# K and V of the first eight halo tiles ahead of the halo loop, with the loads in that order

### What does this kernel compute?

```python
u = x @ w_in   # -> q_a, k_a, v_a, q_r, k_r, v_r, g_r, 512 columns each
# attention: three branches (window, dilation) = (128,1), (512,4), (2048,16),
#            keys and values of up to 2048 tokens before the query
# retention, chunks of 128 tokens, gamma_h = 1 - 2**(-5-h), rotary on q and k:
new_state = exp(lg * C) * state + einsum('bkhd,bkhv->bhdv', k_dec, v)
mix = concat(o_att, y_ret) @ w_out
x1  = LN1(alpha * x + mix)
y   = LN2(alpha * x1 + relu(x1 @ w_up)**2 @ w_down)
```

### Which lines change?

The sixteen units of K and V of near tiles 0 to 7 stand at the head of the list, ahead of the halo loop, with their squares and norm sums; those tiles keep only `kr` and `vr` in the loop. GpSimd's queue loads columns 1 with x 0 to 3, columns 2, the two identity and selector constants, x 4 to 7, columns 4 and 5, then three far tiles. The sync engine loads only the ones table (`vtab`) at once, with a semaphore of its own, and issues cos/sin rows and the other constants after columns 1 are in. V of the 16 near tiles is staged in four buffers: the two of before, and two that own tiles use later (`v_f2`).

```diff
 def first_plan():
-        if m >= 0 and m % 4 == 0:
+        if m < 8:
+            halo_units.append([("kr", p), ("vr", p)])
+            continue
+        if m % 4 == 0:
             todo += [("kT", m // 4, c) for c in range(4)]
-        if m >= 0:
-            todo.append(("v", m))
+        todo.append(("v", m))
         halo_units.append(todo + [("kr", p), ("vr", p)])
...
+    head_units = [[("kT", g, c) for c in range(4)] + [("v", 4 * g + k) for k in range(4)] for g in range(2)]
...
+    v_halo = v_st + [f.bitcast(BF16)[:, 0:VROW] for f in v_f2]
+    def v_stage(m):
+        return v_halo[m % 4] if m < 16 else v_st[m % 2]
...
     first = []
+    for g in range(2):
+        us = [("unit", u) for u in head_units[g]]
+        first += us[0:4] + ([("norm", ("kT", 0))] if g else []) + [("squares", ("kT", g))] + us[4:8]
+    first.append(("norm", ("kT", 1)))
...
-            if q == 0:
+            if q == 0 and g >= 2:
                 todo.append(("squares", ("kT", g)))
-            if q == 1:
+            if q == 1 and g >= 2:
                 todo.append(("norm", ("kT", g)))
...
 def sp_first(e):
-        consts = [(vtab, c_vtab), (kdec, c_kdec), (identf, c_ident), ...
+        consts = [(kdec, c_kdec), (identf, c_ident), ...
+        e.dma_start(out=vtab, in_=c_vtab).then_inc(s_vtab, 16)
+        e.wait_ge(s_winj[1], 64)
         cs_in(e, 0)
...
 def act_read(e, u):      # and the same in pool_combine
-            if m >= 2:
-                e.wait_ge(s_vw[m % 2], 16 * (m // 2))
-            va = v_st[m % 2].rearrange("p (h d) -> p h d", h=8)
+            v_slot_free(e, m)
+            va = v_stage(m).rearrange("p (h d) -> p h d", h=8)
...
 def dve_first(e, own):
-        e.wait_ge(s_const, 96)
         for what, x in first:
...
+        e.wait_ge(s_const, 80)
...
 def pool_first(e, own):
         for q in range(4):
             load_cols(1, q)
             load_x(q)
+        for q in range(4):
+            load_cols(2, q)
         e.dma_start(out=identb, in_=c_ident).then_inc(s_identb, 16)
         e.dma_start(out=hsel, in_=c_hsel).then_inc(s_identb, 16)
-        for j in (2, 4, 5):
+        for k in range(4):
+            load_x(4 + k)
+        for j in (4, 5):
             for q in range(4):
                 load_cols(j, q)
-        for k in range(4):
-            load_x(4 + k)
-            if k < 3:
-                load_far(k)
-        e.wait_ge(s_const, 96)
+        for k in range(3):
+            load_far(k)
+        e.wait_ge(s_vtab, 16)
         for what, x in first:
             if what == "unit":
+                if x == ("kr", 0):
+                    e.wait_ge(s_const, 80)
                 pool_combine(e, x)
```

More of the change, by code:

```diff
@@ L85, in first_plan @@
     last = {}
-    for u in sum(halo_units, []) + sum(group_units, []) + samp_units + sum(own_units, []):
+    for u in sum(head_units, []) + sum(halo_units, []) + sum(group_units, []) + samp_units + sum(own_units, []):
         place[u] = len(place)
@@ L96, in first_plan @@
         dve_after[u] = nd
-    return tiles, first_head, halo_units, group_units, samp_units, own_units, place, bank, before, act_after, dve_after
+    return tiles, first_head, head_units, halo_units, group_units, samp_units, own_units, place, bank, before, act_after, dve_after
 COL = {"q": 0, "qT": 0, "k": 1, "kT": 1, "v": 2, "sv": 2, "qr": 3, "kr": 4, "vr": 5, "gate": 6}
@@ L352, in build @@
     s_Sb = sem("state_bf16")
-    s_vw = [sem("v_stored%d" % i) for i in range(2)]
+    s_vw = [sem("v_stored%d" % i) for i in range(4)]
+    s_vtab = sem("vtab_in")
     s_vpo = [sem("vp_stored%d" % i) for i in range(2)]
@@ L374, in build @@
     c_pool = sem("pool_own_order")
-    (tiles, h0s, halo_units, group_units, samp_units, own_units,
+    (tiles, h0s, head_units, halo_units, group_units, samp_units, own_units,
      place, bank, unit_before, act_after, dve_after) = first_plan()
@@ L402, in build, with v_slot, v_slot_free @@
         rot_after[p] = total
+    def v_slot(m):
+        return m % 4 if m < 16 else m % 2
+    def v_slot_free(e, m):
+        n = len([k for k in range(m) if v_slot(k) == v_slot(m)])
+        if n:
+            e.wait_ge(s_vw[v_slot(m)], 16 * n)
     def group_done(g):
@@ L464, in sp_first @@
     def sp_first(e):
-        consts = [(vtab, c_vtab), (kdec, c_kdec), (identf, c_ident), (jflip, c_jflip), (delta, c_delta), (drow, c_drow)]
+        consts = [(kdec, c_kdec), (identf, c_ident), (jflip, c_jflip), (delta, c_delta), (drow, c_drow)]
         def stored(u):
@@ L487, in stored @@
                 e.wait_ge(s_one, m + 1)
-                e.dma_start(out=VV.ap()[m * 128:(m + 1) * 128, :], in_=v_st[m % 2]).then_inc(s_vw[m % 2], 16)
+                e.dma_start(out=VV.ap()[m * 128:(m + 1) * 128, :], in_=v_stage(m)).then_inc(s_vw[v_slot(m)], 16)
                 if m >= 16:
@@ L518, in sp_first @@
         for s in range(2):
-            e.wait_ge(s_vw[s], 16 * 16)
+            e.wait_ge(s_vw[s], 16 * 12)
+            e.wait_ge(s_vw[2 + s], 16 * 4)
             e.wait_ge(s_vpo[s], 16 * 8)
@@ L714, in dve_read @@
                 e.wait_ge(s_vpo[i % 2], 16 * (i // 2))
+            else:
+                e.wait_ge(s_vw[2 + i], 64)
             e.tensor_copy(out=v_f2[i % 2], in_=src).then_inc(s_evd, 1)
@@ L1168, in chunks @@
                 yield u, a - 8 * k, b - 8 * k
-    s_vt = s_vw + s_vpo + s_kTo + s_hank[0:2]
-    vt_count = [256, 256, 128, 128] + [64] * 4 + [96] * 2
+    s_vt = s_vw + s_vpo + s_kTo
+    vt_count = [192, 192, 64, 64] + [128, 128] + [64] * 4
     s_wd = sem("w_down_in")
```

### What did one profiled run look like?

How to read it: one execution, slowest core, us unless ns; L and a number is a source line. 1 busy time by engine, 2 the same in 40 slices (tenths; PEclk the granted TensorE clock), 3 DMA queues, 4 the chain that set the end, 5 groups by cost and what they waited for, 6 DMA issues and landing times.

```text
span 1278.5 us, 22707 instructions; the slowest of 8 cores (1262.5 to 1278.5 us)
## 1 busy us (share of the span) xinstructions
PE 1074.6 (84%) x7006; PEld 543.6 (43%) x7006; DVE 580.8 (45%) x1433; ACT 370.6 (29%) x567; POOL 540.7 (42%) x648
## 2 busy tenths in 40 slices
PE   2697899999469989987434699989998999989995
PEld 0354555433235545554312344444444444445342
DVE  0242444434557778887438304740385027710122
ACT  0122222222025656665412232123212322123000
POOL 5274655121004433445215573337542773246332
PEclk9798999999579999998567799999999999989998
DMA  9889975874246768765998695129622872048001
GB/s 148 129 135 165 153 126 104 196 153 130 61 108 158 161 167 194 177 194 124 191 229 201 121 153 118 55 92 156 115 99 83 136 145 84 34 83 133 1 33 50
DMA packets 98756, 162.83 MB, mean 127 GB/s; under 512 B 12524, under 2 KB 54760, under 8 KB 97616
## 3 DMA queue, kind: packets, MB, share of 16 engines
q0 software_dynamic: 31952, 74.24, 36.3%
q1 hardware_dynamic: 64376, 78.73, 21.8%
q10 hardware_dynamic: 2312, 8.41, 1.6%
HBM read 195.68 MB, written 39.87 MB: 184 GB/s over the span
## 4 chain that ended last, share of the span: by engine, by line
PE 68%; DMA 10%; DVE 7%; issue 5%; POOL 5%; ACT 3%; POOLq 1%; SPq 1%; DVEq 0%; ACTq 0%
PE pp L1667 17%; PE pp L1642 17%; PE pp L574 12%; PE pp L550 6%; PE pp L1615 4%; DMA arenaX<-w_in 2%; PE pp L1277 2%; DMA ATT<-arenaY 2%; DMA arenaZ<-OL 2%; DMA arenaY<-c_cs 1%; PE pp L1656 1%; POOL arenaX L842 1%; DMA arenaX<-xt 1%; ACT arenaX L1354 1%; POOLq L447 1%
## 5 line engine op out<-in xcount | busy, mean ns | idle before, releaser
L574 PE MATMUL pp<-arenaX,arenaY 128*128 128x512 bf16 (+2 forms) x1080 | 248.0, 376 | 14.8 <-DMA arenaX<-w_in 9.9
L1642 PE MATMUL pp<-arenaY 128*128 128x512 bf16 x1024 | 234.7, 388 | 10.0 <-ACT arenaY L1722 9.2
L1667 PE MATMUL pp<-arenaX,arenaY 128*128 128x512 bf16 x1024 | 223.1, 379 | 0.0
L1911 POOL TENSOR_TENSOR arenaY<-arenaY 128x512 bf16<-128x512 f32 x128 | 132.4, 1034 | 118.1 <-ACT arenaY L1739 117.2
L1642 PEld LDWEIGHTS pp<-arenaY 128*128 128x128 bf16 x1024 | 99.1, 99 | 129.3 <-issue 21.1
L574 PEld LDWEIGHTS pp<-arenaX,arenaY 128*128 128x128 bf16 x1080 | 99.0, 100 | 129.0 <-issue 36.7
L1667 PEld LDWEIGHTS pp<-arenaX,arenaY 128*128 128x128 bf16 x1024 | 99.7, 98 | 118.4 <-issue 0.4
L1354 ACT ACTIVATE arenaX<-pp,negm 128x1024 bf16<-128x1024 f32 x96 | 107.3, 1118 | 122.4 <-PE pp L1277 109.6
L828 POOL TENSOR_TENSOR arenaY<-arenaY 128x256 bf16<-128x256 f32 (+4 forms) x76 | 47.2, 621 | 204.6 <-DVE arenaY L744 204.4
L1739 ACT ACTIVATE arenaY<-pp 128x512 f32<-128x512 f32 x128 | 76.5, 598 | 164.0 <-PE pp L1642 121.4
L550 PE MATMUL pp<-arenaY,arenaX 128*128 128x512 bf16 x384 | 89.2, 391 | 28.1 <-DMA arenaY<-xt 24.3
(11 more groups left out here) (199 smaller groups left out, 1457.0 us busy)
## 6 DMA issues: line engine op xcount, KB each, us to landing
arenaY<-w_up POOLq DMA_DIRECT2D x64, 512.0 KB, 6.5
arenaY<-xt POOLq DMA_DIRECT2D x49, 256.0 KB, 7.3
arenaX<-VV SPq DMA_DIRECT2D x69, 130.0 KB, 3.9
arenaX<-w_down POOLq DMA_DIRECT2D x8, 1024.0 KB, 9.6
arenaX<-w_in POOLq DMA_DIRECT2D x28, 256.0 KB, 15.9
arenaX<-xt POOLq DMA_DIRECT2D x26, 256.0 KB, 7.7
arenaZ<-xo SPq DMA_DIRECT2D x10, 512.0 KB, 5.1
y_p<-arenaZ ACTq DMA_DIRECT2D x10, 512.0 KB, 2.7
```

Of the source, the lines that this page charges most:

```text
L574: ins = e.matmul(out[:, c0:512], lhsT=x_t[:, c, :], rhs=wj[j][:, c, c0:512], start=c == 0, stop=c == 7)
L1642: ins = e.matmul(ps[use % 4], lhsT=wup[rk % 4][:, k % 2, c, :], rhs=x1T[:, c, :], start=c == 0, stop=c == 7)
L1667: ins = e.matmul(ps[use % 4], lhsT=hT[:, c, t * 128:(t + 1) * 128], rhs=wdn[:, c, half * 512:(half + 1) * 512], start=c == 0, stop=c == 31)
L1911: e.tensor_tensor(out=hT[:, k, :], in0=relu_t[hk % 2], in1=relu_t[hk % 2], op=ALU.mult).then_inc(s_hT, 1)
```

### How fast was the old version?

| | before |
|---|---|
| median of 3 runs (lowest to highest) | 1283.43 us (1280.51 to 1290.99) |
| profiled execution, span of the slowest core | 1278.5 us |
| spans of the 8 cores | 1262.5 to 1278.5 us |
| TensorE matmul busy | 1074.6 us (84%) |
| VectorE / GpSimd / ScalarE busy | 580.8 / 540.7 / 370.6 us |
| GpSimd's DMA queue, share of 16 engines | 36.3% |
| chain that ended last | TensorE 68%, DMA 10%, VectorE 7%, issue 5%, GpSimd 5% |

### What was predicted before the run?

The prediction took load waits, then mainly TensorE with the table store and cos/sin load, to bound the stretch to about 120 us. 3.5 + 10 = 13.5 us earlier, kept to the end, gave 1270 us, range 1261 to 1280.

### What happened to the run time?

Change in run time: -0.47%.

The change makes the kernel a little faster: 1282.0 us (median of 20 runs) against 1288.16 (20 runs of the kernel before), ratio 0.9953, 95% interval 0.9933 to 0.9972, so about 6 us. 13.5 us were forecast. The medians are over all 20 runs; the ratio leaves out those in which one die ran some per cent slower at a lower clock (one of the kernel before, five of the changed one).

What follows compares the result with a forecast made beforehand.

Steps and rivals of the forecast that it cites:

- The first products and the hole: Kernel start: sixteen K and V products, about 28 us, fill TensorE's load waits; no hole at full clock until about 52.
- tile 6 near 63 us: Halo loop: TensorE was to reach tile 6 near 63 us instead of 66.57, counted as 3.5 us earlier.
- Of the 14 us taken out I count 10.: Tile 6 to K of the third halo group: 10 of 14 us count, as table store and cos/sin load also stand there.
- Behind it the products are TensorE's, so this reaches the end.: After K of the third halo group: TensorE's products are unchanged, so the 13.5 us gained reach the kernel's end.
- The earlier start: Front of the kernel: constants, about 1 MB, leave the first loads, worth up to 5 us; TensorE begins near 21.
- The way named for the other side: Halo loop, 60 to 120 us: loads and cos/sin rows hold it; nothing gained, 3 us lost, 1286; no separate chance given.

### Why was the prediction right in direction and wrong in size?

**The main cause.** The kernel gained 6 us of the 13.5 forecast because loads, not TensorE, set the pace of the halo loop's first part and of its start. Between the loop's tile 6 (the fifth near tile) and the first product of K of the third halo group (near tiles 8 to 11), TensorE was busy 39.9 us before the change and 27.9 after it, but idle 7.8 us before and 12.0 after; of the idle time its waits for x went from 2.1 to 9.1 us (means of the eight cores). And tile 6 itself started 5.3 us later. With twelve w_in pieces (3.1 MB) moved out of the loop's first half and nothing else touched, K of the fourth group (near tiles 12 to 15) started 12.4 us earlier in the changed kernel (146.3 us against 158.7), TensorE's idle time between the two points above fell from 12.0 to 5.5 us, and the kernel took 1269.84 us, 0.9892 of the old kernel's time where the change alone has 0.9953. The same move in the old kernel brought 6.1 us at that mark.

**The first products and the hole.** Forecast: TensorE begins near 21 us and works without a hole at full clock until about 52. Right: it began at 19.3 (mean of the cores), and the sixteen products were done at 51.7 on the slowest core, with holes of under 1 us. The clock was granted at 1.00 from 40 to 50 us, where it had been at 0.50, the lower of its two levels (1.2 GHz), behind TensorE's waits.

**The step that failed: tile 6 near 63 us.** Forecast: 3.5 us earlier than before. Measured: 5.3 us later (70.4 against 65.1, means of the cores). The forecast let the loop follow at once on the products and left out what it starts with. Its first tile needs columns 5 of w_in (the retention's v), which were load 20 of the first batch and are now load 24. The four x tiles moved ahead of them are 1.05 MB, some 6.5 us at 160 GB/s (an estimate from the windows, 128 to 178 GB/s from 40 to 55 us), and the stores of V 1 to 7, up to 0.9 MB, fall into that stretch now. The constants are not to blame: with them at the front again columns 5 were in use at 56.5 us. The first batch moves at the same pace in both orders (7.75 and 7.66 MB by 50 us), so columns 5 were in use at 57.5 us instead of 45.9, and TensorE waited 6.42 us for them on the slowest core. How the delay is shared between the x tiles and the stores was not measured. Work brought forward into a stretch full of transfers pushed the transfers of the next step back.

**"Of the 14 us taken out I count 10."** From tile 6 to K of the third halo group the loop took 39.9 us instead of 47.7, so 7.8 us came off: less than the 10 counted. With the later start that leaves 2.5 us at K of the third group, where 13.5 were forecast. The prediction named the reason itself, the cos/sin load behind the table store under a full DMA share, but took it for one link in the chain. It was the traffic as a whole. When the cos/sin rows were issued 7 us earlier, TensorE waited 9.7 us instead of 1.0 for the four loads of table rows that had changed places with them, and the kernel was no faster than before the change (ratio 1.0005). With the twelve w_in pieces out of the way in both kernels, this stretch is 10.2 us shorter with the change (30.2 us against 40.4). The clock fell too: from 80 to 100 us it was granted at 0.92 to 1.00 on the eight cores before and at 0.75 to 0.89 after; what that cost by itself was not measured.

The Trainium skill says the same of the queues: in "DMA: Bandwidth & Descriptors", section "Issuing engines are not separate DMA queues", transfers started by the scalar, sync or gpsimd engine end on the same 16 DMA engines and interleave there. By that rule the sync engine's rows would slow down with GpSimd's loads, and the trace agrees: the cos/sin rows, issued by the sync engine, took a median of 8.6 us to land in the first 120 us of the changed kernel, and 6.0 us with nothing changed but the twelve w_in pieces of GpSimd's queue moved later.

**"Behind it the products are TensorE's, so this reaches the end."** Right in the main. From the third to the fourth group's K TensorE was busy 42.9 of 46.8 us before and 43.6 of 48.4 after, though the transfers stay at 0.86 to 1.05 of the engines until 160 us (core 5, stretches of 20 us). The 1.6 us by which this stretch is longer, and so the 0.9 us that are left at the fourth group, are no more than the scatter of the cores. The 12.4 us gained there by moving the twelve pieces arrived whole at the attention stage (12.6).

**The earlier start.** Forecast: up to 5 us from the constants leaving the front. They did bring it (4.4 us), and nothing of it can be seen in the time: with the constants put back, TensorE began 4.2 us later, columns 5 came in no later, and the kernel took 1281.17 us, ratio to before 0.9966 with an interval (0.9946 to 0.9985) that overlaps that of the whole change (0.9933 to 0.9972).

**The way named for the other side** was that the loop is held by loads, TensorE waits longer for the same landings, its clock drops more, and V stores behind the delayed constants hold the evictions. All four are in the trace, the last without a cost to TensorE (0.16 us idle where ScalarE waited 4.53 for a V store). But it did not make the kernel slower: the loop still became shorter by more than it began late.

**What stays open.** The marks of one profiled execution each show 0.9 us at the fourth group and 0.1 at the attention stage, and the times of 20 runs show 6. At the fourth group the cores of one kernel lie up to 13 us apart (153.5 to 166.9 us before), and the profiled execution of the old kernel was as quick as its quickest of 20, so these marks can't settle a gain of 6 us; where in the kernel it lies was not measured.

### What carries over to other kernels?

Before work is moved into a hole of the busy engine, look at the DMA share there and in the stretch the work is taken from. Where both are near 1, as here, and the engine's waits end with loads, taking TensorE work out of the stretch brings little (here 6 us in time), and taking bytes out can bring more (here another 12 us at the mark behind the stretch and some 8 in time). A reordering of loads has to be followed to the last one that the next step needs, since at a fixed pace every load put ahead delays one behind. And an earlier load helps only while it doesn't stand in front of what is needed sooner.

### What was not expected of the hardware?

Eight V stores of 130 KB took twice as long to land as before, and with two buffers more the evictions still waited for them. GpSimd's full load queue is not the main reason. The sync engine now issues the constants, tables and cos/sin rows, about 1.1 MB, at 18 to 28 us, just ahead of the first store at 31. With them at the front again, and the rest of the changed kernel as it is, the stores took 7.6 us, and ScalarE waited for none of them. The rows of the first 120 us (KB each, median us to landing; slowest core): the kernel before, the changed one, and the changed one with the constants at the front.

```profile
VV<-arenaY SPq DMA_DIRECT2D x8, 130.0 KB, 6.3
```

```profile
VV<-arenaY SPq DMA_DIRECT2D x8, 130.0 KB, 13.0
```

```profile
VV<-arenaY SPq DMA_DIRECT2D x9, 130.0 KB, 7.6
```

ScalarE's and GpSimd's waits in the changed kernel (GpSimd's is idle time, most of it with nothing to do):

```profile
48.96 0.60 ACT L683 ACTIVATE arenaY<-pp 128x512 bf16<-128x512 f32 x1 [4.53 <-DMA VV<-arenaY]
48.99 0.22 POOL L842 CAST arenaY<-vtab 128x8 bf16<-128x8 f32 x1 [28.13 <-DMA VV<-arenaY]
```

And the loop that waits for loads also loses clock: on core 5 the granted clock of the changed kernel was 0.83 from 80 to 120 us, where TensorE was busy 13.07 and 17.02 of 20 us; before the change it was 1.00 there, at 17.18 and 15.62 us busy. With columns 0 loaded early it was 0.72 from 80 to 100, at 10.78 us busy.
